# A new order of solo, pair and quad rounds in the second expert layer, and one rule for handing back ring slots

## What was changed

In the second expert layer the list of rounds is built anew: solo(0), then three times (5, 6 and 6 pairs, a solo, a quad, a solo), then 5 pairs and solo(7). That makes 8 solos, 22 pairs and 3 quads, 33 rounds. The caps of ranks 44 to 51 become 64 rows. In both expert layers a ring slot is handed back differently. Before, a piece was marked used by its own last matmul, or, for the last lane of parts 1 and 2, by the next matmul that asks. Now all pieces whose last step was the step before are queued once the next step's pieces have landed, and the first matmuls of that step hand them back, one each.

```diff
--- before.py
+++ after.py
@@ -257,12 +257,12 @@
             steps += [(k + 1, 0), (k + 1, 1)] if k + 1 < n else []
             steps.append((k, 2))
         self.order, last = [], {}
-        for k, part in steps:
+        for at, (k, part) in enumerate(steps):
             for r in rounds[k].ranks:
                 if (r, part) not in self.order:
                     self.order.append((r, part))
-                last[r, part] = k
-        self.last = last
+                last[r, part] = at
+        self.freed = {step: [self.order.index(w) for w in self.order if last[w] == at - 1] for at, step in enumerate(steps)}
         self.cap = [max(rd.first + P // len(rd.ranks) for rd in rounds if r in rd.ranks) for r in range(EXPERTS)]
         assert sorted(self.order) == [(r, part) for r in range(EXPERTS) for part in range(3)]
 
@@ -278,12 +278,15 @@
         first += solo(4 + 2 * i) + solo(5 + 2 * i) + pair(40 + 2 * i)
     for r in range(28, 32):
         first += solo(r)
-    quad = lambda r: [Round(tuple(range(r, r + 4)))]
-    second, at = [], {"S": 0, "P": 8, "Q": EXPERTS - 20}
-    for kind in "SPPPSQSPPPSQSPPPPSQSPPPPQPPPPQS":
-        made, count = {"S": (solo, 1), "P": (pair, 2), "Q": (quad, 4)}[kind]
-        second += made(at[kind])
-        at[kind] += count
+    second, at = solo(0), 8
+    for i, n in enumerate((5, 6, 6)):
+        for r in range(at, at + 2 * n, 2):
+            second += pair(r)
+        at += 2 * n
+        second += solo(2 * i + 1) + [Round(tuple(range(52 + 4 * i, 56 + 4 * i)))] + solo(2 * i + 2)
+    for r in range(at, 52, 2):
+        second += pair(r)
+    second += solo(7)
     return [Experts(first), Experts(second)]
 
 
@@ -1314,6 +1317,7 @@
                         p = ph.first + plan_.order.index((r, part))
                         pe.wait_ge(piece_full[p % SLOTS], 16 * (p // SLOTS + 1))
                         views.append(ring[:, p % SLOTS, :])
+                    done.extend(piece_used[(ph.first + j) % SLOTS] for j in plan_.freed[k, part])
                     return views
 
                 done = [piece_used[(ph.first - 1) % SLOTS]]
@@ -1322,15 +1326,6 @@
 
                     if done:
                         m.then_inc(done.pop(0), 1)
-
-                def used_up(k, part, r, m):
-
-                    if plan_.last[r, part] == k:
-                        free = piece_used[(ph.first + plan_.order.index((r, part))) % SLOTS]
-                        if part and r == rounds[k].ranks[-1]:
-                            done.append(free)
-                        else:
-                            m.then_inc(free, 1)
 
                 def gate_up(k):
 
@@ -1347,8 +1342,6 @@
                                        start=(part == c == 0), stop=(part == 1 and c == 3))
                                 if c < 3:
                                     freeing(m)
-                                else:
-                                    used_up(k, part, r, m)
                     m.then_inc(full, 1)
 
                 def hidden_turned(k):
@@ -1371,8 +1364,6 @@
                                    start=(c == 0), stop=(c == 1))
                             if c == 0:
                                 freeing(m)
-                            elif half:
-                                used_up(k, 2, r, m)
                     m.then_inc(full, 1)
 
                 def summed_rows(k, half):
```

## What the kernel has to compute

```python
D_MODEL, N_EXPERTS, TOP_K, EXPERT_DIM, MOE_BLOCK = 1024, 64, 8, 256, 128

def moe_ffn(h, w_router, e_bias, w_gate, w_up, w_down, s_gate, s_up, s_down):
    scores = jax.nn.sigmoid((h @ w_router).astype(jnp.float32))
    _, idx = lax.top_k(scores + e_bias.astype(jnp.float32), TOP_K)
    wts = jnp.take_along_axis(scores, idx, axis=-1)
    wts = wts / wts.sum(-1, keepdims=True) * ROUTE_SCALE
...
    def expert_block(args):
        tok, e = args
        xb = h_pad[tok]
        a = jax.nn.silu(xb @ w_gate[e]) * (xb @ w_up[e])
        return a @ w_down[e]

    yb = lax.map(expert_block, (slot_tok.reshape(n_blocks, MOE_BLOCK), block_e))
    y = yb.reshape(n_slots, d) * slot_w[:, None].astype(h.dtype)
    routed = jnp.zeros((n_tok + 1, d), h.dtype).at[slot_tok].add(y)[:n_tok]
    shared = (jax.nn.silu(h @ s_gate) * (h @ s_up)) @ s_down
    return routed + shared
```

## Where the time went without the edit

| what | before |
| --- | --- |
| median of 3 runs | 3637.05 us (3636.66 to 3640.78) |
| the profiled execution's own time / its span | 3637.05 us / 3635.3 us |
| PE busy | 3303.5 us (91%) |
| chain that ended last | PE 70%, DMA 14%, DVE 8% |
| HBM | 243 GB/s over the span |
| expert loop of the second layer, 3084 to 3590 us | PE busy 479.92 of 506.00 us, 399 GB/s |
| experts of the first layer, 2150 to 2760 us | PE busy 543.46 of 610.00 us, 354 GB/s |

### Profiler output for the unedited kernel

One profiled execution on the slowest core, in us unless ns is written; L12 is line 12 of the kernel. 1 busy time (PEld: TensorE's weight loads), 2 busy tenths in 40 slices (PEclk: granted clock), 3 DMA queues, 4 the chain that ended last, 5 costly groups with the idle time before them and its releaser, 6 DMA issues.

```text
span 3635.3 us, 40167 instructions
## 1 busy us (share of the span) xinstructions
PE 3303.5 (91%) x14384; PEld 2230.1 (61%) x14384; DVE 1379.2 (38%) x3091; ACT 532.3 (15%) x1114; POOL 399.7 (11%) x453
## 2 busy tenths in 40 slices
PE   6799999999999999998998998889994998999997
PEld 4688877888888887787664533434442676333333
DVE  5566525565025565565363322222213033111112
ACT  2210112001011003100031111111111021111111
POOL 0000011001010000000111221211211102000000
PEclk9899999999999999999999899999997999999998
DMA  7577533774436762465200489999993314999994
GB/s 285 193 299 299 220 116 139 299 270 160 151 116 240 281 254 81 179 239 218 94 24 12 174 289 368 379 359 351 361 354 140 104 35 171 383 408 411 408 406 201
DMA packets 136163, 860.80 MB, mean 237 GB/s; under 512 B 21424, under 2 KB 24880, under 8 KB 38448
## 3 DMA queue, kind: packets, MB, share of 16 engines
q1 hardware_dynamic: 94992, 672.18, 47.3%
q0 software_dynamic: 40272, 185.13, 15.0%
q10 hardware_dynamic: 720, 1.13, 0.1%
HBM read 848.90 MB, written 36.18 MB: 243 GB/s over the span
## 4 chain that ended last, share of the span: by engine, by line
PE 70%; DMA 14%; DVE 8%; issue 4%; ACT 1%; POOL 1%; SPq 0%; POOLq 0%; DVEq 0%; ACTq 0%
PE ps L742 15%; PE ps L1099 11%; PE ps L1346 10%; DMA ring<-stream_in 9%; PE ps L1080 8%; PE ps L838 8%; PE ps L1370 6%; DMA arena<-mod_stream_in 3%; PE ps L1388 3%; DVE arena L1861 2%; PE ps L1307 1%; DMA moe_out<-arena,slot_token 1%; PE ps L1275 1%; PE ps L754 1%; PE ps L797 1%
## 5 line engine op out<-in xcount | busy, mean ns | idle before, releaser
L1346 PE MATMUL ps<-ring,arena 128*64 128x512 f32 (+2 forms) x2112 | 600.9, 625 | 73.1 <-DMA ring<-stream_in 72.5
L1346 PEld LDWEIGHTS ps<-ring,arena 128*64 128x64 f32 (+2 forms) x2112 | 218.5, 155 | 395.9 <-issue 394.2
L1861 DVE SCALAR_TENSOR_TENSOR arena<-arena,cond 128x512 f32<-128x512 f32 x602 | 426.6, 748 | 84.9 <-DMA arena<-mod_stream_in 75.7
L1099 PE MATMUL ps<-arena,ring 128*128 128x256 f32 x2048 | 451.3, 383 | 3.7 <-DVE arena L2177 3.7
L1099 PEld LDWEIGHTS ps<-arena,ring 128*128 128x128 f32 x2048 | 392.7, 192 | 58.3 <-issue 4.4
L1080 PE MATMUL ps<-H,ring 128*128 128x256 f32 x1920 | 422.0, 381 | 0.2
L1080 PEld LDWEIGHTS ps<-H,ring 128*128 128x128 f32 x1920 | 364.1, 191 | 50.0 <-issue 1.7
L1370 PE MATMUL ps<-ring,arena 128*64 128x512 f32 (+2 forms) x1056 | 304.9, 608 | 15.8 <-DMA ring<-stream_in 9.0
L1529 ACT ACTIVATE arena<-ps 128x512 f32<-128x512 f32 (+2 forms) x352 | 178.9, 508 | 814.6 <-PE ps L742 327.5
L2382 DVE TENSOR_TENSOR arena<-arena,ps 128x256 f32<-128x256 f32 x81 | 34.1, 421 | 631.8 <-ACT arena L1752 631.8
L1370 PEld LDWEIGHTS ps<-ring,arena 128*64 128x64 f32 (+2 forms) x1056 | 101.6, 150 | 189.2 <-issue 173.9
(11 more groups left out here) (275 smaller groups left out, 3269.1 us busy)
## 6 DMA issues: line engine op xcount, KB each, us to landing
ring<-stream_in SPq DMA_DIRECT2D x618, 1024.0 KB, 9.1
arena<-mod_stream_in POOLq DMA_DIRECT2D x124, 1024.0 KB, 5.1
YS<-mod_stream_in SPq DMA_DIRECT2D x12, 1024.0 KB, 4.8
arena<-mod_stream_in SPq DMA_DIRECT2D x8, 1024.0 KB, 13.2
moe_out<-zeros POOLq DMA_DIRECT2D x10, 256.0 KB, 5.5
moe_in<-YS POOLq DMA_DIRECT2D x1, 2048.0 KB, 9.2
moe_out<-arena POOLq DMA_DIRECT2D x1, 2048.0 KB, 9.5
YS<-moe_out POOLq DMA_DIRECT2D x1, 2048.0 KB, 18.9
```

Source lines behind the costliest of these rows:

```text
L1099: m = mm(out[:, i * T:(i + 1) * T], w[:, c * P:(c + 1) * P], f_h[:, 16 * half + c, :], start=(half == c == 0), stop=(half == 1 and c == 15))
L1346: m = mm(out[at, :], e_xt[:, k % 2, 4 * part + c, at], w[:, c * TC:(c + 1) * TC], start=(part == c == 0), stop=(part == 1 and c == 3))
L1861: ins = stt(acc, w, x, acc, MUL, ADD)
```

## On the chip

The edit cost 1.0% of the run time.

| what | before | after |
| --- | --- | --- |
| median | 3636.86 us (3633.82 to 3640.78, 4 runs) | 3674.79 us (3669.88 to 3679.59, 4 runs) |
| ratio to before | | 1.0104, 95% interval 1.0089 to 1.0118 |
| the profiled execution's own time / its span | 3637.05 / 3635.3 us | 3669.65 / 3667.9 us |
| first layer, first gate/up to last down | 676.47 us | 679.13 us |
| second layer's loop | 502.40 us | 531.64 us |

The kernel became slower by 37.9 us, outside the range that was given. The profiled execution is one of the quicker ones of the changed kernel, so the two spans lie only 32.6 us apart. In it the second layer's loop is 29.2 us longer, and that is most of these 32.6 us.

The account below looks back on a forecast made before the run. In the second layer's expert loop TensorE's rounds and the 1 MB weight pieces were taken to bind almost equally. Loop 31.8 - 29.7 + 12 = +14 us, first layer +1: +15 us, about 3652 us, range 3640 to 3665.

Parts of the forecast that it names:

- a round costs 15.9 us on TensorE whatever it carries: Second layer's expert loop: about 15.9 us per round; 33 rounds instead of 31 add 31.8 us of TensorE work.
- the waits of the old list's two worst quads, with the low clock behind them, go: Second layer's loop: two quads without a solo ahead wait 5.17 and 5.68 us, second halves 5.2 us longer; could come back.
- The forecast of +14 us for the loop: Second layer's loop: 31.8 us for rounds, less 29.7 if every wait went, plus 12 for the remaining quads.
- 12 us for the three quads that stay: Second layer's loop: 4 us of waiting for each remaining quad, a little above 2.37 because slots return one step later.
- Only 1 us: First layer: the late release adds 1 us to pairs already waiting 52.8 us, as several other loads are in flight.
- The strongest way to the other side: Both layers: evenly spread demand ends quad waits, first layer's pairs wait 8 us or more less; about 3629 us; faster 0.05.

## Looking back

### Why the prediction was wrong

The forecast was +15 us, 3652 us; the changed kernel takes 3674.79 us, +37.9. The main cause of the measured loss is the new rule of handing back ring slots, which the forecast took for a trifle: the same new list of rounds with the old rule takes 3652.35 us against 3638.3 us, +14; the new rule with the old list takes 3686.96 us against 3638.3 us, +48.7.

**That a round costs 15.9 us on TensorE whatever it carries: right for pairs and quads.** With a quarter of the bytes per load in the second layer, so that hardly a wait was left, the loop of 31 rounds took 473.75 us and that of 33 took 507.10; less 1.8 us of waits that is 15.8 us a round. Two rounds more (four pairs in place of two quads) are 31.6 us. This is the larger term of the list's part, and it would be there with any way of loading.

**The forecast that the waits of the old list's two worst quads, with the low clock behind them, go: right as to the list.** With the new list and the old rule the two quads were gone with their waits. The loop's waits for pieces fell from 24.5 to 10.3 us, and the time lost to the lower clock in the quads' second halves was 4.7 us (5.34 and 6.59 us instead of 3.64). 31.6 us for the rounds, less 14.2 us of waits, less some 2.2 us of clock (6.9 before, counting one slow down stretch of 1.7 us), is 15 us; the loop became 13.7 us longer. The forecast of +14 us for the loop comes close to this kernel, not to the changed one, and in part by chance: it had 12 us for the three quads that stay, where they cost 14.9 us here, and it left out 1.7 us of low clock that went with the old quads.

**The step that failed: 12 us for the three quads that stay.** It was read from a quad that had waited 2.37 us under the old rule, with a little added for the new rule. That quad was the lightest of the three that stood behind a solo round in the kernel before; the other two had waited 4.05 and 2.49 us. Neither the low clock behind the waits that stay nor waits before the down matmuls were given a price of their own. Under the new rule the three waited 5.85, 4.96 and 6.23 us, the down matmuls behind them another 6.3 us, and the second halves ran 5.7 us longer at the lower clock: 29 us. With that the loop's sum closes: 31.6 us for the rounds, less 31.4 us of waits and low clock before, plus 29 us now, is 29 us, and the loop became 29.2 us longer. The traces show two mechanisms.

- A quad's second half is four pieces, and the last two of them need the slots of the pair's down pieces just ahead. The old rule gave one of these back with the down matmul itself: its load went out 2.3 us before the quad's gate/up began. The new one gives both back in the quad's first matmuls; the loads go out 1.2 and 2.3 us after the start, when the DMA engines have nearly run dry (busy for 0.16 of the 1.8 us ahead of the first of them), and the second lands 9.3 us after the quad's start. When only the down slots were put back under the old rule, that load went out 2.3 us ahead of the first quad's gate/up again, the three waits fell to 4.11, 2.47 and 2.80 us and the loop by 9.0 us; the kernel took 3660.51 against 3640.11 us.
- The hand-back stands behind the wait for the next step's pieces. So while TensorE waits for a second half, the four slots of the first half, long used, load nothing: for 2 us behind the wait the DMA engines moved 0 GB/s, and the next down matmuls wait in their turn. When only those slots were put back under the old rule, these later waits fell from 6.3 to 0.8 us and the loop by 6.5 us. The whole kernel then took 3670.06 against 3640.11 us, which can't be told from the changed one.

The Trainium skill ("DMA: Bandwidth & Descriptors", Bandwidth) lists 341 GB/s for one transfer of 1 MB and 425 GB/s for one of 16 MB, for transfers issued from GpSimd and timed without the issue. The trace is lower than the first figure: a 1 MB piece that SyncE issued while the DMA engines had next to nothing else to do took 4.8 us from issue to landing, about 218 GB/s, though a second load joined it on the way. The measured number is the one that counts here. With these two loads alone in flight the DMA engines moved 250 GB/s in the 8.4 us up to the end of TensorE's wait; with the ring kept full they moved 373 GB/s in such a wait and over 420 GB/s in slices of the loop before.

**"Only 1 us" in the first layer: too small.** It was argued that several other loads are in flight there. Three kernels with the old rule (the one before, the one with the new list alone, the one before with short loads in the second layer) took 676.47, 672.78 and 670.75 us from the first gate/up to the last down matmuls of that layer, three with the new one (the changed one, the one with the old list, the changed one with short loads) 679.13, 683.70 and 680.00: 7.6 us more on average, by one trace each. Their piece waits, gate/up and down together, rose from 55.6 to 65.2 us on average. With only the down slots under the old rule the layer took 677.23 us, with only the slots of the first halves 684.71 us, so a single length is good to a few us. Here is the place, in the timeline of PE, in the kernel before:

```profile
2127.64 6.66 PE L1346 MATMUL ps<-ring,arena 128*64 128x512 f32 x16 [3.98 <-DMA ring<-stream_in]
...
2201.68 5.35 PE L1346 MATMUL ps<-ring,arena 128*64 128x512 f32 x16 [4.11 <-DMA ring<-stream_in]
```

and in the changed kernel:

```profile
2127.29 6.36 PE L1341 MATMUL ps<-ring,arena 128*64 128x512 f32 x16 [7.14 <-DMA ring<-stream_in]
...
2205.13 4.99 PE L1341 MATMUL ps<-ring,arena 128*64 128x512 f32 x16 [7.41 <-DMA ring<-stream_in]
```

Both are second halves of a pair, and with the down slots under the old rule they waited 4.11 and 4.25 us again. Most of the later pairs of this layer hardly changed.

**The strongest way to the other side**, an even demand by which the remaining quads stop waiting and the kernel gets faster, did not come: even under the old rule each still waited 2.5 to 5.1 us. In the changed kernel the DMA engines were busy for 0.64 of the 8.4 us up to the end of the first quad's wait and moved 250 GB/s, where they were busy for 0.95 and moved 373 GB/s in such a wait before. So under the new rule it was not the rate of the DMA engines that the quad lacked, but slots at the right time.

The sum, by loops and layers: list 14 us, rule in the second layer 15.6 us, rule in the first layer 7.6 us, together 37 us of the measured 37.9. This adds a difference of medians to differences of single traces, so that it meets the total so well is partly luck; by the medians alone the rule makes 22.4 us (3674.79 less 3652.35).

### What to carry to other kernels

In a ring that is kept full, the time of a hand-back matters, at the same number of loads: 22 us here. Draw for the step that waits which slots its pieces need and what gives these back, and do not put a hand-back behind a wait for other pieces without need. Grouping work to fill the array (one quad in place of two pairs) is worth one full round each time, here 15.8 us, as long as the burst of weights that a group needs costs less in waits. A wait of a few us on TensorE has a second price behind it, the matmuls at the lower clock, here 1.4 to 2.9 us behind those where the clock fell.

### What the runs showed of the hardware

Four lanes in separate column groups cost hardly more than one lane: half a quad's gate/up took 3.64 us with 32 matmul records, half a solo's about 3.5 us with 8. A wait of 2.67 us was followed by a stretch at the lower clock (5.34 us instead of 3.64) and one of 2.51 us was not; in the kernel before, one of 4.05 us was not either (3.64 us behind it). So such a wait can't be priced by its length alone. That one load out of eight, sent some 3.5 us later against the start of the first quad's gate/up, lengthens the waits behind it by 1.7 to 3.4 us (4.11, 2.47 and 2.80 us against 5.85, 4.96 and 6.23), although the loads are 1 MB each and their median time to landing is 9.1 us in the kernel before, had not been expected.
